# Splitting the evacuation of transposed attention weights between ScalarE and VectorE in a hybrid decoder step

## The edit

VectorE copies the transposed weights of the second group, ScalarE still those of the first. In VectorE's stream the copies stand behind the masking and the maxima of pair m+1, ahead of pair m's remaining "rest" and of its sum; a new semaphore, pt1_ready, follows them. TensorE waits for both signals ahead of the product with the values. The number of copies is as before.

```diff
@@ TensorE, pair_out
                     pe.wait_ge(S["pt_ready"], 6 * l + m + 1)
+                    pe.wait_ge(S["pt1_ready"], 6 * l + m + 1)
                     ps, done = bank(("O", l, m))
@@ ScalarE, loop over the pairs
                     rest(PAIR_RESTS[m][0])
-                    for g in range(NKV):
-                        for kc in range(nkc):
-                            evac(("T", l, m, g, kc), PT_p[g][0:w, kc, :], 512, w)
+                    for kc in range(nkc):
+                        evac(("T", l, m, 0, kc), PT_p[0][0:w, kc, :], 512, w)
                     signal("pt_ready")
@@ VectorE, loop over the pairs
                     if m < 5:
                         pair_softmax(m + 1)
+                    w, nkc = pair_width(m)
+                    for kc in range(nkc):
+                        dve.wait_ge(*filled(("T", l, m, 1, kc)))
+                        V.tensor_copy(PT_p[1][0:w, kc, :], bank_of(("T", l, m, 1, kc))[0:w, 0:512]).then_inc(free(("T", l, m, 1, kc)), 1)
+                    dve.wait_ge(*released(("T", l, m, 1, nkc - 1)))
+                    signal("pt1_ready")
                     for i in PAIR_RESTS[m][1:]:
                         rest(i)
                     pair_out(m)
```

More of the change, by code:

```diff
@@ L347, in build @@
         names = ("const_in par_in tables_in x_in0 x_in1 ptab_in sq_ready xn_ready x_ready small_ready gates_ready qkv_ready qksq_ready "
-                 "inv_ready qkinv_ready rot_cos qk_ready vtok_ready vcT_ready vc_ready smax exp_ready norm_ready pt_ready "
+                 "inv_ready qkinv_ready rot_cos qk_ready vtok_ready vcT_ready vc_ready smax exp_ready norm_ready pt_ready pt1_ready "
                  "qbd_ready scmax sc_exp pc_ready ptc_ready ssmax ss_exp pts_ready orow_ready gT_ready attn_done "
```

## The program it belongs to

```python
def masked_softmax(s, mask):
    p = jax.nn.softmax(jnp.where(mask, s.astype(jnp.float32), NEG_INF), axis=-1)
    return jnp.where(mask, p, 0.0)
...
        s_c = jnp.einsum('qgrd,cgd->qgrc', qi, k_cmp[b]) * scale
        p_c = masked_softmax(s_c, (cmp_end[None, :] <= qp[:, None])[:, None, None, :])
        o_c = jnp.einsum('qgrc,cgd->qgrd', p_c, v_cmp[b])
...
        p_s = masked_softmax(s_s, m_s.reshape(qb, N_KV, 1, k_sel * SEL_BLOCK))
        o_s = jnp.einsum('qgrm,qgmd->qgrd', p_s, v_g.reshape(qb, N_KV, k_sel * SEL_BLOCK, HEAD_DIM))
...
        s_w = jnp.einsum('qgrd,kgd->qgrk', qi, wb[:, 0]) * scale
        p_w = masked_softmax(s_w, m_w[:, None, None, :])
        o_w = jnp.einsum('qgrk,kgd->qgrd', p_w, wb[:, 1])
...
    o_nsa = jnp.einsum('bthk,btkhd->bthd', g_nsa, o_br).reshape(bsz, t, Q_DIM)
```

## Where the time went without the edit

| | before |
|---|---|
| median of 3 runs | 2107.12 us (2103.08 to 2109.8) |
| the profiled execution's own time | 2107.71 us |
| its span | 2106.0 us |
| PE (TensorE matmul) busy | 2031.2 us, 96% |
| DVE (VectorE) busy | 426.5 us, 20% |
| ACT (ScalarE) busy | 324.1 us, 15% |
| mean granted TensorE clock | 0.982 |

### One profiled run, no edit

How to read it: one execution, slowest core, us unless ns; L and a number is a source line. 1 busy time by engine, 2 the same in 40 slices (tenths; PEclk the granted TensorE clock), 3 DMA queues, 4 the chain that set the end, 5 groups by cost and what they waited for, 6 DMA issues and landing times.

```text
span 2106.0 us, 40435 instructions
## 1 busy us (share of the span) xinstructions
PE 2031.2 (96%) x17072; PEld 1203.1 (57%) x17072; DVE 426.5 (20%) x1129; ACT 324.1 (15%) x850; POOL 107.5 (5%) x199
## 2 busy tenths in 40 slices
PE   8998999999999999899999899999999999999996
PEld 6876677777777778567776433343434343434332
DVE  2234465110000132437432200000000000000001
ACT  2243121110000123522211110010101000001010
POOL 2110120000000001120000000000000000000001
PEclk9999999999999999999999899999999999999998
DMA  8752653523333334453332799999999999999996
GB/s 304 285 206 105 218 194 116 228 107 140 140 131 130 120 117 154 148 201 143 114 126 104 266 391 392 420 378 420 386 412 383 401 386 407 392 404 394 407 401 261
DMA packets 97803, 549.28 MB, mean 261 GB/s; under 512 B 12736, under 2 KB 29152, under 8 KB 38880
## 3 DMA queue, kind: packets, MB, share of 16 engines
q1 hardware_dynamic: 84144, 492.82, 60.1%
q0 software_dynamic: 11472, 46.86, 6.2%
q10 hardware_dynamic: 2016, 7.08, 1.0%
HBM read 532.90 MB, written 22.13 MB: 264 GB/s over the span
## 4 chain that ended last, share of the span: by engine, by line
PE 51%; issue 44%; DVE 2%; ACT 1%; DMA 1%; POOL 1%; POOLq 0%; DVEq 0%; SPq 0%
PE bank L469 41%; PE bank L610 3%; PE bank L640 1%; PE bank L665 1%; PE bank L857 1%; ACT phase_region L1213 1%; PE bank L727 1%; PE bank L749 1%; PE bank L793 0%; DVE phase_region L1602 0%; PE bank L488 0%; PE bank L653 0%; PE bank L536 0%; PE bank L579 0%; POOL xn L1190 0%
## 5 line engine op out<-in xcount | busy, mean ns | idle before, releaser
L992 PE MATMUL bank<-wring,phase_region 128*32 128x512 f32 (+2 forms) x9728 | 872.9, 521 | 11.2 <-ACT phase_region L1213 8.6
L469 PE MATMUL bank<-xn,wring 128*128 128x288 f32 x2496 | 639.9, 415 | 5.7 <-DVE phase_region L1602 3.6
L992 PEld LDWEIGHTS bank<-wring,phase_region 128*32 128x32 f32 x9728 | 309.6, 110 | 569.2 <-issue 531.7
L469 PEld LDWEIGHTS bank<-xn,wring 128*128 128x128 f32 x2496 | 478.3, 194 | 146.3 <-issue 10.5
L1213 ACT ACTIVATE phase_region<-bank 128x384 f32<-128x384 f32 (+14 forms) x244 | 87.8, 440 | 425.4 <-PE bank L959 205.4
L469 PE MATMUL bank<-phase_region,wring 128*128 128x288 f32 x608 | 148.2, 407 | 3.1 <-DVE mark L1529 2.4
L469 PEld LDWEIGHTS bank<-phase_region,wring 128*128 128x128 f32 x608 | 115.3, 190 | 36.0 <-DVE mark L1529 3.4
L2075 DVE TENSOR_TENSOR tmp<-phase_region,bank 128x512 f32<-128x512 f32 x32 | 22.0, 687 | 543.2 <-PE bank L992 543.2
L1483 ACT ACTIVATE phase_region<-bank 128x512 f32<-128x512 f32 (+1 forms) x48 | 25.2, 543 | 537.1 <-PE bank L992 537.1
L2088 DVE COPY phase_region<-bank 32x256 f32<-32x256 f32 x32 | 13.5, 420 | 297.0 <-PE bank L992 296.7
L610 PE MATMUL bank<-pages,wring 128*64 128x128 f32 (+1 forms) x1024 | 58.9, 276 | 0.0
(11 more groups left out here) (332 smaller groups left out, 1155.1 us busy)
## 6 DMA issues: line engine op xcount, KB each, us to landing
wring<-in_wstream SPq DMA_DIRECT2D x449, 1024.0 KB, 7.4
pages<-in_cmp_pages POOLq DMA_DIRECT2D x64, 128.0 KB, 4.0
pages<-in_cmp_pages SPq DMA_DIRECT2D x64, 128.0 KB, 4.2
pages<-in_slc_pages SPq DMA_DIRECT2D x64, 128.0 KB, 4.6
pages<-in_slc_pages POOLq DMA_DIRECT2D x64, 128.0 KB, 4.4
out_win_keep<-in_win_rows POOLq DMA_DIRECT2D x2, 4064.0 KB, 27.8
y_rows<-phase_region ACTq DMA_DIRECT2D x18, 384.0 KB, 5.2
pages<-in_win_kT POOLq DMA_DIRECT2D x4, 1024.0 KB, 5.2
```

The source lines that it names most:

```text
L469: mm = nc.tensor.matmul(ps[:, 0:width], wb, rhs(k), start=(k == 0), stop=(k == n - 1))
L992: mm = nc.tensor.matmul(ps[QT * q:QT * q + QT, 0:n], lhsT, w, start=start, stop=stop)
```

## On the chip

New time over old: 1.0099, so slower.

| | before | after |
|---|---|---|
| median | 2106.30 us (4 runs, 2103.08 to 2109.80) | 2127.01 us (4 runs, 2125.37 to 2128.57) |
| profiled execution | 2107.71 us, span 2106.0 | 2126.51 us, span 2124.8 |
| mean granted TensorE clock | 0.982 | 0.978 |
| VectorE busy / ScalarE busy | 426.5 / 324.1 us | 437.1 / 316.5 us |

The kernel became slower: the ratio is 1.0099, with a 95% interval of 1.0080 to 1.0118, about 20.7 us.

A forecast was written before the change was run, and what follows sets the result against it. The prediction took TensorE to bound this stretch, almost without a gap. Waits of 2.35 + 3.55 + 0.25 = 6.15 us per layer, 12.3 us in two layers, gave 2119.4 us, range 2113.5 to 2125.0.

The forecast's parts named there:

- TensorE bounds the stretch, and the win is at most part of 5 us: Ahead of six value products TensorE waits 5.0 us for ScalarE; halving ScalarE's copies would remove about half.
- Pairs 0, 2 and 4 are neutral because a projection covers the copies: A second projection between transposes and value product hides the copies, so these pairs neither win nor lose.
- The place in VectorE's order is what costs: In pairs 1 and 3 the new copy queues, unhidden, behind the whole masking and maxima of the next pair.
- The terms of waiting: Later value products in pairs 1 and 3, later copies in pair 5: 2.35 + 3.55 + 0.25 = 6.15 us per layer.
- 2.35 us for pair 1: Pair 1's value product starts at 120.95 instead of 118.60 us, after VectorE's copy of 0.68 and a signal.
- 4.6 minus a vanishing bank wait of 1.0 for pair 3: Pair 3's value product starts 4.6 us later; a 1.0 us PSUM bank wait behind it vanishes: about 3.55 us.
- 0.25 for pair 5: With no next pair, VectorE's two copies of the last transposes end about 0.25 us later than ScalarE's four did.
- The clock, "some 1.7 us either way": Longer gaps may shift where TensorE's clock falls, by some 1.7 us either way.
- The rival by which later stages give the delay back: Weight stream fills its ring during gaps; only the shorter ScalarE wait remains, about 2104.5 us; chances: faster 0.03, same 0.06.

## Review

### Why the prediction had the cause right and the size too small

The kernel lost 20.7 us (2106.30 to 2127.01, ratio 1.0099, interval 1.0080 to 1.0118), where 12.3 us and a range of 6 to 18 us had been forecast. The main cause of the loss (a pair is one query tile with one branch, six to a layer): VectorE takes its copy in program order, behind the masking and maxima of the next pair, and in pairs 1 and 3 TensorE has nothing else to do until that copy is signalled. It idles 3.14 us ahead of the value product of pair 1 and 5.39 us ahead of pair 3's, instead of 0.81 us each, in both layers. Of the 19.2 us by which the pairs grew in the two profiles, 12.2 are this waiting and 6.9 are a lower TensorE clock in the work behind it.

- **TensorE bounds the stretch, and the win is at most part of 5 us: right.** Its waits ahead of the value products grew from 5.0 to 19.3 us.
- **Pairs 0, 2 and 4 are neutral because a projection covers the copies: right.** With the copies of pairs 1 and 3 alone given back to ScalarE the kernel took 2109.31 us, ratio 1.0007 (0.9993 to 1.0021), and its six pairs 0.3 and 0.2 us more than before in the two layers.
- **The place in VectorE's order is what costs: right, and shown apart from the copying.** With ScalarE copying everything and only VectorE's late signal left, the kernel still took 2125.70 us. With VectorE's copies moved ahead of the masking in pairs 0 to 3 it took 2108.94 us.
- **The terms of waiting: right to a few hundredths.** Forecast were 2.35 us for pair 1, 4.6 minus a vanishing bank wait of 1.0 for pair 3, and 0.25 for pair 5. Measured were 3.14 - 0.81 = 2.33, 5.39 - 0.81 = 4.58 with the bank wait of 1.00 gone, and 1.10 - 0.89 = 0.21. The sum is 6.12 us a layer, 12.2 in all.
- **The clock, "some 1.7 us either way": this term was mis-sized, and it had one sign only.** It was left out of the central value as if it could cancel, and its size is about that of one slow stretch (before the change the last scores took 3.60 us in layer 0 and 2.00 in layer 1). Behind three of the four longer gaps the granted clock of TensorE, which had been 1.00 in the same work before except for one stretch, fell to 0.50, that is to 1.2 instead of 2.4 GHz; behind pair 1 of layer 1 it stayed at 1.00. In layer 0, pair 1's value product and the first half of the work on the compressed pages behind it took 130.97 - 119.86 = 11.11 us instead of 126.94 - 118.60 = 8.34: 2.8 us. The value product, last scores and following projection of pair 3 in layer 1 took 0.8 + 1.8 + 0.9 = 3.5 us more. Pair 3 of layer 0 lost only 0.7 us, since its scores had run at 0.54 before already. Together 6.9 us, and 12.2 + 6.9 = 19.1 us. Timed by themselves, the pairs of layer 0 from their first scores on grew from 83.30 to 92.86 us and those of layer 1 from pair 0's value product on from 70.88 to 80.51, 19.2 us together. The spans differ by 18.8 us, because the rest of the run nearly cancels: 3.1 us more between the two stretches, where the clock was lower in places (a granted 0.66 instead of 1.00 in layer 1's first scores), and 3.5 us less elsewhere.

That this part is the clock, and not other work, was shown by filling the gaps with useless matmuls (five in pair 1, nine in pair 3): no value product started earlier (4.2 us behind the start of its transposes in pair 1, 6.5 in pair 3, as without the filling), but the kernel took 2119.50 us, ratio 1.0059 (1.0043 to 1.0076), 11.8 us over the runs of before beside it. The growth of the pairs fell from 19.2 to 14.0 us, 5.2 of the 6.9 us; most of what was left of the clock's part is one projection of layer 1 at a granted 0.72, 1.5 us longer than before. Behind pair 1 of layer 0 the granted clock was then 1.00 instead of 0.74, and the last scores of layer 1 took 2.00 us instead of 3.79. The Trainium skill, in "TensorE: Matmul & The Clock Gate", section "What's actually happening", says that a clock gate sets TensorE's rate by how busy it has been recently. The traces agree in the main: a granted 0.50 behind three of the four idle gaps, and 1.00 behind the same gaps filled, except for the last scores of layer 0 (0.59).

The rival by which later stages give the delay back, since the weight stream fills its ring during the gaps, did not occur: the experts' stage, from its first matmul to the end of the span, took 922.57 us before and 920.44 after, 2 us and not 12.

What stays open is why the same gap lowers the clock one time and not another: 3.14 us ahead of pair 1 did so in layer 0 and not in layer 1 of the same run. Of the 20.7 us between the medians, the profiled pair of executions shows 18.8; the rest lies within the scatter of single runs (3 to 7 us).

### What to carry to other kernels

Price work that moves from a busier engine to an idler one by what stands ahead of it in that engine's program order, not by busy shares: here VectorE was 20% busy, and its signal came 2.9 us behind ScalarE's in pair 1 and 5.1 us behind it in pair 3. Where the waiting engine is TensorE and it bounds the kernel, price the work behind each new gap at the lower clock too, as a cost and not as scatter: here three of four new gaps were followed by a granted 0.50, and 12.2 us of waits cost another 6.9. Put such a copy only where TensorE has something to do meanwhile, or ahead of work that TensorE does not soon wait for: with the copies ahead of the masking in pairs 0 to 3 the kernel took 2108.94 us, but the last scores then waited 2.11 us for that masking instead of 1.00.

### What the runs showed of the hardware that was not expected

Useless matmuls made a kernel faster: with some 14 us of them added into TensorE's gaps, and no value product started earlier, the changed kernel took 2119.50 us instead of 2127.01. The clock also fell behind short gaps: before the change, gaps of 0.81 and 1.00 us in pair 3 of layer 0 were followed by a granted 0.54, while the same two gaps in layer 1 were followed by 1.00; in the run with the gaps filled, a projection behind gaps of 0.35 and 1.79 us ran at 0.72, and before the change the same projection behind the same gaps at 1.00. VectorE's copy of a 128x512 tile from PSUM took 0.68 us, ScalarE's 0.60, and a tile of 15 rows took VectorE 0.67, nearly as long.
